# Opening four projection tiles at once at the start of a hybrid decoder layer

**Profiler page.** One profiled execution on the slowest core, in us unless ns is written; L12 is line 12 of the kernel. 1 busy time (PEld: TensorE's weight loads), 2 busy tenths in 40 slices (PEclk: granted clock), 3 DMA queues, 4 the chain that ended last, 5 costly groups with the idle time before them and its releaser, 6 DMA issues.

```text
span 909.3 us, 11673 instructions
## 1 busy us (share of the span) xinstructions
PE 854.3 (94%) x4358; PEld 515.2 (57%) x4358; DVE 450.9 (50%) x840; ACT 239.0 (26%) x377; POOL 94.9 (10%) x159
## 2 busy tenths in 40 slices
PE   2899999999999999998999999999999999898887
PEld 2678899888787776786444443343443333333233
DVE  2477777246567656536644344344354342524235
ACT  3542443346547646132000000000000000000340
POOL 1100222010000006021010110110110100000000
PEclk9999999999999999999999999999999999999999
DMA  9989356452160207538799999999999999999995
GB/s 310 346 296 315 103 197 232 154 217 81 55 192 19 80 3 264 226 157 354 285 396 423 421 421 420 422 421 421 422 420 422 421 422 421 422 422 421 423 418 237
DMA packets 67630, 275.05 MB, mean 302 GB/s; under 512 B 8756, under 2 KB 29756, under 8 KB 40452
## 3 DMA queue, kind: packets, MB, share of 16 engines
q1 hardware_dynamic: 62324, 264.93, 73.8%
q0 software_dynamic: 3952, 9.19, 2.8%
q10 hardware_dynamic: 1312, 0.34, 0.2%
HBM read 263.71 MB, written 14.70 MB: 306 GB/s over the span
## 4 chain that ended last, share of the span: by engine, by line
PE 64%; SPq 25%; DMA 4%; DVE 2%; ACT 2%; issue 2%; DVEq 0%
PE ps L803 28%; SPq L508 18%; PE ps L1222 12%; PE ps L1241 6%; PE ps L1196 4%; SPq L523 4%; DMA arena<-in_w_expert_up 3%; SPq L434 2%; PE ps L1010 2%; PE ps L917 1%; PE ps L963 1%; PE ps L1206 1%; DMA arena<-in_w_in 1%; PE ps L1309 1%; PE ps L952 1%
## 5 line engine op out<-in xcount | busy, mean ns | idle before, releaser
L1222 PE MATMUL ps<-arena,hT 128*64 128x512 f32 x1024 | 229.3, 596 | 6.3 <-DMA arena<-in_w_expert_up 5.6
L1222 PEld LDWEIGHTS ps<-arena,hT 128*64 128x64 f32 x1024 | 69.6, 137 | 148.4 <-issue 132.9
L2241 DVE TENSOR_SCALAR hT<-hT 128x256 f32<-128x256 f32 x32 | 9.4, 294 | 239.4 <-ACT hT L1645 239.4
L1241 PE MATMUL ps<-arena,hT 128*64 128x512 f32 x512 | 116.9, 598 | 11.9 <-DMA arena<-in_w_expert_down 11.8
L803 PE MATMUL ps<-slot_r,xs_r 128*128 128x512 f32 x320 | 105.4, 403 | 1.8 <-issue 1.8
L803 PE MATMUL ps<-xs_r,slot_r 128*128 128x512 f32 x320 | 101.0, 397 | 3.2 <-DVE hT_r L1759 1.9
L803 PE MATMUL ps<-slot_r,hT_r 128*128 128x512 f32 x224 | 88.1, 393 | 0.0
L803 PEld LDWEIGHTS ps<-slot_r,xs_r 128*128 128x128 f32 x320 | 77.4, 262 | 8.9 <-issue 2.2
L1241 PEld LDWEIGHTS ps<-arena,hT 128*64 128x64 f32 x512 | 34.1, 136 | 73.6 <-issue 58.7
L1641 ACT ACTIVATE hT<-ps,slot_rstd 128x512 f32<-128x512 f32 x32 | 22.0, 687 | 200.4 <-PE ps L1196 200.4
L803 PEld LDWEIGHTS ps<-xs_r,slot_r 128*128 128x128 f32 x320 | 58.3, 188 | 16.9 <-issue 3.3
(11 more groups left out here) (321 smaller groups left out, 1051.4 us busy)
## 6 DMA issues: line engine op xcount, KB each, us to landing
arena<-in_w_expert_gate SPq DMA_DIRECT2D x64, 1024.0 KB, 24.8
arena<-in_w_expert_up SPq DMA_DIRECT2D x64, 1024.0 KB, 26.8
arena<-in_w_expert_down SPq DMA_DIRECT2D x32, 2048.0 KB, 29.4
arena<-in_w_ada SPq DMA_DIRECT2D x12, 1024.0 KB, 12.0
arena<-in_w_in SPq DMA_DIRECT2D x12, 1024.0 KB, 10.4
xn<-in_w_ada SPq DMA_DIRECT2D x12, 1024.0 KB, 4.9
arena<-in_w_branch_gate SPq DMA_DIRECT2D x4, 2048.0 KB, 9.6
xs<-in_x SPq DMA_DIRECT2D x8, 512.0 KB, 8.3
```

Of the source, the lines that this page charges most:

```text
L1222: mm = pe.matmul(ps[64 * h:64 * h + 64, 2, :], xeT[:, xb, k, CAP * j:CAP * (j + 1)], w_gu(b)[:, :, k, 256 * h:256 * h + 256], start=(k == ...
L1241: mm = pe.matmul(ps[64 * h:64 * h + 64, 4, :], hhT[:, f % 2, 64 * (f // 2):64 * (f // 2) + 64], w_dn(b)[:, f, h * CH:(h + 1) * CH], start= ...
```

**Timings so far.**

| what | before |
|---|---|
| time, median of 3 runs | 912.02 us (911.5 to 914.12) |
| profiled execution: time, span | 911.22 us, 909.3 us |
| TensorE matmul busy | 854.3 us, 94% of the span |
| VectorE busy | 450.9 us, 50% |
| ScalarE busy | 239.0 us, 26% |
| chain that ended last, by engine | PE 64%, SPq 25%, DMA 4%, DVE 2%, ACT 2% |
| largest parts of that chain by line | PE L803 28%, SPq L508 18%, PE L1222 12% |

**Reference program.**

```python
c_act = jax.nn.silu(c)
mod = c_act @ w_ada[l] + b_ada[l]                  # (1, 6 * 1024)
shift1, scale1, gate1, shift2, scale2, gate2 = jnp.split(mod[:, None, :], 6, axis=-1)
h = rms_norm(x, g_norm_mix[l]) * (1 + scale1) + shift1   # (1, 512, 1024)
proj = h @ w_in[l]                                 # q, k, v of both attentions
...                                                # attention, gates, output projection
h2 = rms_norm(x, g_norm_ffn[l]) * (1 + scale2) + shift2
x = x + gate2 * hierarchical_moe(h2, ...)          # 32 experts
```

**Modification.** The load of the second weight half of chunk 0 moves from behind the fourth modulation group and the positions to a place behind the second modulation group. Tiles 0 to 3 are all open from the start, tile 3 in bank 3, and a helper `first_tiles(k, half)` runs one k-step of two tiles. TensorE takes k-steps 0 to 3 of the first two tiles, then those of the other two between the later modulation groups, then k-steps 4 to 7 of all four. ScalarE splits the second half two groups earlier; on VectorE the low parts of both k-steps come ahead of the addition for the next group from the second group on, and the low part of the weights' second half is made in the second group. The splits of the following chunks stay where they are in the order.

```diff
--- before.py
+++ after.py
@@ -354,6 +354,9 @@
         QK_FIRST, QK_LAST = C_QK0 * NT, C_KRES * NT + NT - 1
         VAR_2 = 1 + (QK_LAST - QK_FIRST + 1) + 1
 
+        def proj_bank(u):
+            return 3 if u == 3 else u % 3
+
         def s_bank(s):
             return 2 * (s % 2)
 
@@ -433,11 +436,10 @@
                 for r in range(2):
                     sp.dma_start(ada_first(j)[:, :, 256 * r:256 * r + 256], ada_rows[:, :, D * r + 256 * j:D * r + 256 * j + 256]
                                  ).then_inc(ada_in[2 * j + r], 16)
-                if j == 0:
-                    load_half(0, 0)
+                if j < 2:
+                    load_half(0, j)
             with nc.allow_non_contiguous_dma(reason="512 positions, by token tile"):
                 sp.dma_start(pos_i[:, 0:NT], positions[0].rearrange("(t p) -> p t", p=P)).then_inc(pos_in, 16)
-            load_half(0, 1)
             sp.wait_ge(hT_ps, KC)
             def load_ada(n):
 
@@ -803,30 +805,43 @@
                     mm = pe.matmul(out_ps, lhsT, rhs, start=(k == 0 and i == 0), stop=(k == KC - 1 and i == 2))
                 return mm
 
-            pe.wait_ge(whi_ok, 1)
-            pe.wait_ge(wlo_ok, 1)
-            for k in range(KC):
-                if k in (1, 3, 5):
-                    first_columns(k // 2 + 1)
+            def first_tiles(k, half):
+
+                pe.wait_ge(whi_ok, half + 1)
+                pe.wait_ge(wlo_ok, half + 1)
                 pe.wait_ge(hi_ok, k + 1)
                 pe.wait_ge(lo_ok, k + 1)
-                for u in range(2):
+                for u in (2 * half, 2 * half + 1):
                     a = [w(0)[:, k, u * P:(u + 1) * P] for w in (w_hi, w_lo)]
-                    mm = split_product(ps[:, u, :], a, [h[:, k, :] for h in (h_hi, h_lo)], k)
+                    mm = split_product(ps[:, proj_bank(u), :], a, [h[:, k, :] for h in (h_hi, h_lo)], k)
                     if k == KC - 1:
                         mm.then_inc(proj_done, 1)
-                if k in (1, 3):
-                    first_rows(k // 2 + 2)
-
-            for u in range(2, NU):
+
+            first_tiles(0, 0)
+            first_columns(1)
+            first_tiles(1, 0)
+            first_tiles(2, 0)
+            first_tiles(3, 0)
+            first_rows(2)
+            first_tiles(0, 1)
+            first_columns(2)
+            first_tiles(1, 1)
+            first_tiles(2, 1)
+            first_rows(3)
+            first_tiles(3, 1)
+            first_columns(3)
+            for k in range(4, KC):
+                for half in range(2):
+                    first_tiles(k, half)
+
+            for u in range(NT, NU):
                 ch, t = divmod(u, NT)
-                if t == 0 or u == 2:
+                if t == 0:
                     pe.wait_ge(whi_ok, 2 * ch + 2)
                     pe.wait_ge(wlo_ok, 2 * ch + 2)
-                if u >= 3:
-                    pe.wait_ge(proj_act, u - 2)
-                    if QK_FIRST <= u - 3 <= QK_LAST:
-                        pe.wait_ge(gain_ok, u - 3 - QK_FIRST + 1)
+                pe.wait_ge(proj_act, u - 2)
+                if QK_FIRST <= u - 3 <= QK_LAST:
+                    pe.wait_ge(gain_ok, u - 3 - QK_FIRST + 1)
                 for k in range(KC):
                     if ch == C_SB:
                         a = [w(ch)[:, k, t * P:(t + 1) * P] for w in (w_hi, w_lo)]
@@ -834,7 +849,7 @@
                     else:
                         a = [h[:, k, tokens(ch, t)] for h in (h_hi, h_lo)]
                         b = [w(ch)[:, k, :] for w in (w_hi, w_lo)]
-                    mm = split_product(ps[:, u % 3, :], a, b, k)
+                    mm = split_product(ps[:, proj_bank(u), :], a, b, k)
                 mm.then_inc(proj_done, 1)
                 if u == KC + 2:
                     ada_total(0)
@@ -1422,7 +1437,7 @@
                 act.activation(hT[:, cc, :], ps[:, cc % 4, :], ACT.Copy).then_inc(hT_act, 1)
             act.wait_ge(xn_ok, NT)
             for cc in range(KC):
-                if cc == KC - 2:
+                if cc == KC // 2:
                     split_hi(0, 1)
                 if cc % 2 == 1:
                     act.wait_ge(cols_ok, cc // 2 + 1)
@@ -1459,7 +1474,7 @@
                     act.activation(sin16[:, :, HALF:ROPE_DIM], sin_arg, ACT.Sin).then_inc(trig_ok, 1)
                     exp_and_ln()
                 act.wait_ge(proj_done, u + 1)
-                bank = ps[:, u % 3, :]
+                bank = ps[:, proj_bank(u), :]
                 if ch == C_SB:
                     act.activation(SBT[:, t, :], bank, ACT.Copy, scale=HD ** -0.5 if t < 2 else 1.0
                                    ).then_inc(proj_act, 1)
@@ -1768,11 +1783,14 @@
                 dve.tensor_scalar(hT[:, cc, :], hT[:, cc, :], cols[:, 0, cc:cc + 1], cols[:, 1, cc:cc + 1],
                                   ALU.mult, ALU.add).then_inc(h_full, 1)
                 h_low(cc)
-                if j < 3:
+                if j == 0:
+                    first_mod(1)
+                h_low(cc + 1)
+                if j == 1:
+                    dve.wait_ge(wlo_ok, 1)
+                    split_lo(0, 1)
+                if j in (1, 2):
                     first_mod(j + 1)
-                h_low(cc + 1)
-            dve.wait_ge(wlo_ok, 1)
-            split_lo(0, 1)
 
 
             dve.wait_ge(consts, 4)
```

**Predicted.** The prediction took TensorE to bound the kernel: four tiles done 3.1 us earlier, but the fifth starting 2.8 us later, carried to the end from 912.0 us, with a cold TensorE perhaps adding a little: 915.2 us, range 913.2 to 917.2.

**Effect.** The kernel needs nearly the same time, 0.47% more.

The changed kernel took 917.12 us (median of 9 runs, 915.37 to 920.59) against 912.70 for the kernel before (9 runs, the three of the table before among them): ratio 1.0047, 95% interval 1.0034 to 1.0061, so 4.4 us slower.

The account below looks back on a forecast made before the run.

Parts of the forecast that it names:

- the main mechanism: Next chunk's weight splits, queued on ScalarE behind copies of tiles two and three, start the fifth tile 2.8 us later.
- The four tiles would end earlier: First four projection tiles on TensorE: done at about 56.6 us instead of 59.7, 3.1 us gained.
- The chain from tile two to the fifth tile: ScalarE and VectorE after tile two's end at 55.2 us: 7.3 us in a row, fifth tile at 62.5 us.
- The delay reaches the end: Everything behind the fifth tile, expert loads too, hangs on TensorE, so its 2.8 us delay was expected to reach the end.
- The clock: TensorE after its idle time before the fifth tile: being cold may add a little, by one reading 1.7 us more.

**Why the prediction was right, and which term was too small.**

The forecast was 915.2 us (913.2 to 917.2), 3.2 us slower; measured were 917.12 us and 4.4 us slower (ratio 1.0047, 1.0034 to 1.0061). The time lies only 0.08 us inside the upper end of the range: the main mechanism was forecast, and one term was too small.

**Main cause.** The change makes the first four projection tiles finish together, while ScalarE's splits of the next chunk's weights still stand behind the copies of tiles two and three in its order of work. The fifth tile, the first of the next chunk, needs both splits and VectorE's low parts behind them. So it starts at 62.84 us instead of 59.73, after 5.78 us in which TensorE does nothing; its slower matmuls behind that wait, judged below, add 2.1 us in the trace to the 3.1 of the late start. With the splits and their low parts put ahead of the first copy, and all else of the change kept, the fifth tile started at 57.37 us and the kernel took 913.03 us: ratio 0.9996 (0.9981 to 1.0011), the whole loss gone. The same move in the old order did nothing (1.0003, 0.9991 to 1.0015), so the splits were not late before; the change made them late.

**The four tiles would end earlier: right.** Forecast 56.6 us, traced 57.05, where the old order took until 59.73. The swapped loads cost TensorE nothing visible there: from 46 us on it runs the last 48 matmuls of the four tiles without a gap.

**The chain from tile two to the fifth tile: right.** The prediction added up copy, split, copy, split and low part, 7.3 us behind the end of tile two, to 62.5 us; the trace has 62.84. Two engines that were 26% and 50% busy set the time, because each takes its work in a fixed order and TensorE needed the last item of it.

**The delay reaches the end: right as a direction.** The prediction had everything behind hang on TensorE and 2.8 us reach the end. The delay is 5.25 us at the end of the fifth tile, 5.4 us at the first experts, and 4.4 us in the timed medians.

**The clock: named, but priced too low.** This is the term that was mis-sized. The prediction read from 64 small matmuls of the early part (3.64 us after an idle time, 1.96 later) that a cold TensorE might add up to 1.7 us, but its total left only 915.2 - 912.0 - 2.8 = 0.4 us for it. In the trace the granted clock is 0.54 from 60 to 64 us and 0.61 from 64 to 68, against 1.00 before, and the fifth tile takes 7.79 us instead of 5.65: 2.1 us. With 23 useless matmuls put into the wait the clock stayed at 1.00 from 60 to 68 us, the experts started 2.1 us earlier than in the changed kernel, and the time was 914.95 us (1.0029, 1.0017 to 1.0041), although the fifth tile started no earlier (63.08 us). The Trainium skill, in "TensorE: Matmul & The Clock Gate", section "HAM oscillation — how this bites in real kernels", describes waits for transfers between groups of matmuls, after which the next group starts cold; the rows here agree for a wait on two other engines, with 0.54 and 0.61 in the stretches that hold the end of the 5.78 us and the matmuls behind it. The sum without this term is 2.8 us, with it 4.9; measured were 4.4. The price differs from run to run: the mean granted clock of the changed kernel's nine runs was 0.996 in the two fastest (915.37 and 915.38 us) and 0.992 in the slowest (920.59).

That the 1.7 us named came near the 2.1 measured is in part luck. It was read from the first 64 small matmuls, and the granted clock of that stretch reads 1.00, in the kernel before and in the changed one. The row of the kernel before (columns as for the clock above):

```profile
18.00:20.00 2.00, 2.00 (x44) 2.00 (x40) 0.00 (x0) 0.00 (x0) 0.00 (x0) 1.00 1.10 348
```

So these rows do not show that a low clock made them slow, and what did stays open. In the trace of the kernel with the splits and one modulation piece moved, a later group of 64 took 3.30 us with the clock at 0.77 and 0.50 (26 to 30 us), so a low clock could have such a price.

**What the prediction did not ask.** It took the 3.1 us that the earlier tiles save for a gain which only the splits cut off. With the splits moved the fifth tile was 2.4 us early, and the time was still that of the kernel before. VectorE takes up the second modulation set piece by piece as it is loaded, and it came to the first q/k tile, the ninth tile, at 88.97 us, later than the 87.82 of the kernel before, after 4.36 us of waiting for one piece's load; TensorE then waited 1.91 us and its clock fell to 0.50 (94 to 96 us). Moving that piece behind the first q/k tile took that wait away and brought others of 1.28 and 1.59 us, where the kernel before has one of 0.81; the time was 912.67 us (1.0006, 0.9995 to 1.0018). The early start is used up by VectorE's next duties; whether another order of them could keep it stays open.

**What to carry to other kernels.**

When tiles are interleaved so that they finish together, look at everything that the evacuating engines do between one tile's copy and the next: work for a later stage that stood there for free moves onto the critical path. Take the splits, loads or conversions of the next stage out from behind those copies before you bunch the tiles. And price an idle TensorE twice, once for the wait and once for the slow matmuls that may stand behind it: here 3.1 us of late start cost 5.25 us by the end of the next tile.

**What the runs showed of the hardware.**

The granted clock fell to its lower level of 1.2 GHz within a single wait: after TensorE went idle at 57.05 us it reads 1.00 in 56 to 60 us, 0.54 in 60 to 64 and 0.61 in 64 to 68 and, with matmuls running again, 1.00 in 68 to 72. A wait of 4.18 us, in the kernel that ran the last k-steps of the two pairs of tiles one pair after the other, brought it down as well (0.50 in 62 to 64 us). More of a surprise, it also fell where the last wait was only 1.91 us long, in the kernel with the splits moved, and matmuls had run without a gap from 80.06 us up to it: 0.88 in 92 to 94 us, 0.50 in 94 to 96, 0.76 in 96 to 98.

The length of a wait did not decide it by itself. With one modulation piece moved behind the first q/k tile's work, TensorE had nearly the same two waits in either order. In the old order (1.25 and 1.59 us) the clock reads 1.00 throughout from 98 to 114 us. In the changed order with the splits moved (1.28 and 1.59 us) it reads 0.75 in 108 to 110 us, 0.50 in 110 to 112 and 0.89 in 112 to 114.

The Trainium skill, in "TensorE: Matmul & The Clock Gate", section "Part 1: The HAM clock gate", gives this gate two levels, 1.2 and 2.4 GHz, and none in between. The trace agrees: in steps of one us the changed kernel reads 0.66 from 60 to 61 us, 0.50 in each step from 61 to 67 and 0.92 from 67 to 68, so the 0.54 and 0.61 above are means over stretches that hold both levels.
